# Expert layer of a hybrid decoder step: all eight gate/up k tiles split in two parts, expert weights in one array, scatter ahead of a wait

## The edit

The eighth k tile of gate and up is split like the others: `SPLIT` is 8, the copy `x_raw` and the unsplit product go, and the rounded and remainder parts of weights and x grow by one tile. The host joins gate, up and down of an expert in one array, row by row of the partitions, and one transfer of 2 MB brings gate and up. GpSimd issues the scatter of a block before it waits for the scatter of the block before. Since the parts of x are larger, some buffers move (`h2_buf`, `sh_actT`, `ffn_sum`, `bcg2`, the rows of x1 and of the shared expert that are read again at the end).

```diff
-SPLIT = 7
+SPLIT = 8
 PARTS = ((0, 4), (4, SPLIT))
...
-        x_raw = region(PROJ0 + 4 * D, 2, KT - SPLIT, T)
...
-                gate = w_exp_gate[0, bass.ds(e, 1)].rearrange("a (p k) f -> (a p) k f", k=KT)
-                up = w_exp_up[0, bass.ds(e, 1)].rearrange("a (p k) f -> (a p) k f", k=KT)
-                sp.dma_start(w_gu[b][:, 0], gate).then_inc(s_wgu[b], 16)
-                sp.dma_start(w_gu[b][:, 1], up).then_inc(s_wgu[b], 16)
+                sp.dma_start(w_gu[b].rearrange("p n k f -> p (n k f)"), w_exp[bass.ds(e, 1), :, 0:W_COLS[0]].rearrange("a p n -> (a p) n")).then_inc(s_wgu[b], 16)
...
-                down = w_exp_down[0, bass.ds(e, 1)].rearrange("a (p k) d -> (a p) k d", k=FK)
-                sp.dma_start(w_dn[b % RING], down).then_inc(s_wdn[b % RING], 16)
...
+                sp.dma_start(w_dn[b % RING].rearrange("p k d -> p (k d)"),
+                             w_exp[bass.ds(e, 1), :, W_COLS[0]:W_COLS[0] + W_COLS[1]].rearrange("a p n -> (a p) n")).then_inc(s_wdn[b % RING], 16)
...
+                    scatter(i * U + b, b)
                     if b:
                         g.wait_ge(s_ys[b - 1], 16 * i + 16)
                     elif not is_first:
                         g.wait_ge(s_ys[U - 1], 16 * i)
                     g.sem_inc(s_free, 1)
-                    scatter(i * U + b, b)
...
                 a.activation(xT_hi[:, b % 2], xT_ps[:, 0:SPLIT], ACT.Copy).then_inc(s_xth, 1)
-                a.activation(x_raw[:, b % 2], xT_ps[:, SPLIT:KT], ACT.Copy).then_inc(s_xth, 1)
...
-                        pe.matmul(out, x_lo, gu_hi[r][:, :, k], start=False, stop=False)
-                for k in range(SPLIT, KT):
-                    o = pe.matmul(out, x_raw[:, b % 2, k - SPLIT], w_gu[q][:, :, k], start=False, stop=(k == KT - 1))
+                        o = pe.matmul(out, x_lo, gu_hi[r][:, :, k], start=False, stop=(k == KT - 1))
...
+    arrays["in_w_exp"] = np.concatenate([np.asarray(inputs[name]).reshape(E, P, -1) for name in experts], axis=2)
```

More of the change, by code:

```diff
@@ L173, in hybrid_step @@
                 norm_post_mix, norm_pre_ffn, norm_post_ffn, w_in, gla_gate_up, gla_gate_bias, ret_norm_w,
-                ret_norm_b, gla_norm_w, w_out, w_router, router_bias, w_exp_gate, w_exp_up, w_exp_down, w_sh_gate,
-                w_sh_up, w_sh_down, consts, y_prompt, y_sample, ret_p, gla_p, ret_s, gla_s, mod_rows, h2_rows, expert_rows, kept_rows):
+                ret_norm_b, gla_norm_w, w_out, w_router, router_bias, w_sh_gate, w_sh_up, w_sh_down, w_exp, consts, y_prompt, y_sample, ret_p, gla_p, ret_s, gla_s, mod_rows, h2_rows, expert_rows, kept_rows):
     ctx = ExitStack()
@@ L297, in hybrid_step @@
         shared = region(PROJ0 + 5 * D, NT, D)
-        x_raw = region(PROJ0 + 4 * D, 2, KT - SPLIT, T)
         HB0 = XT0 + 4 * SPLIT * T
-        h2_buf = region(HB0, 2, D)
+        h2_buf = region(XT0 + 28 * T, 2, D)
+        assert XT0 + 28 * T + 2 * D <= PROJ0 + PT * IN_W + C_GV and 24 * T + FK * NS <= 28 * T
         w_sh = region(MOD0, KT, 2 * FF)
@@ L336, in hybrid_step @@
         sh_silu = region(XT0 + NT * FF, 2, FF)
-        sh_actT = [region(HB0 + 2 * D + t * FF, FK, P) for t in range(PT)] + [region(HB0 - 2 * T, FK, NS)]
-        assert HB0 + 2 * D + PT * FF <= WORK0 and (NT + 2) * FF <= HB0 - XT0
+        sh_actT = [region(at + t % 2 * FF, FK, P) for t, at in enumerate(2 * [HB0 + 2 * D] + 2 * [WORK0 + 10 * D])] + [region(XT0 + 24 * T, FK, NS)]
+        assert HB0 + 2 * D + 2 * FF <= WORK0 and (NT + 2) * FF <= HB0 - XT0
         chunk_at = sb("chunk_at", [P, MAXC])
@@ L349, in hybrid_step @@
         ranks_high = [region(a, 2, D) for a in (ST0 + W_COLS[0], MOD0, MOD0 + 2 * D, _consts["dret"][0], HB0)]
-        ffn_sum = [region(a, D) for a in (HB0 + 2 * D, POS0, _consts["dret_s"][0], WORK0, ST0)]
-        assert HB0 + 3 * D <= WORK0 and POS0 + D <= XT0
+        ffn_sum = [region(WORK0 + 10 * D, 2, HT0 + 4 * D - WORK0 - 10 * D)[:, :, 0:512]] + \
+                  [region(a, 2, 512) for a in (POS0, _consts["dret_s"][0], WORK0, ST0)]
+        assert POS0 + D <= XT0
         sq2 = region(WORK0 + 8 * D, D)
-        bcg2 = [region(WORK0 + W_COLS[0] + W_COLS[1] + 2 * SPLIT * FF, D), region(HT0 + 2 * SPLIT * FF, D)]
-        assert WORK0 + W_COLS[0] + W_COLS[1] + 2 * SPLIT * FF + D <= HT0 and HT0 + 2 * SPLIT * FF + D <= ST0
+        bcg2 = [region(PROJ0 + 4 * D, D), region(PROJ0 + 9 * D, D)]
+        x1_again = [x1[:, t] for t in range(PT)] + [region(WORK0 + 9 * D, D)]
+        shared_again = [shared[:, t] for t in range(PT)] + [region(HT0 + 3 * D, D)]
         ps = ctx.enter_context(nc.psum_tensor("ps", [P, 8, 512], F32))
@@ L657, in _, with kept @@
                 store_h2(t)
-            def kept(first, buf):
+            def kept(first, buf, sample):
                 yield kept_rows[first:first + SEQ, :].rearrange("(t p) d -> p t d", p=P), buf[:, 0:PT]
-                yield kept_rows[first + SEQ:first + N, :], buf[0:NS, PT]
+                yield kept_rows[first + SEQ:first + N, :], sample[0:NS]
             def load_gate_up(j, b, wait):
@@ L679, in load_down @@
                     sp.wait_ge(s_dlo, j - RING + 1)
-                down = w_exp_down[0, bass.ds(e, 1)].rearrange("a (p k) d -> (a p) k d", k=FK)
-                sp.dma_start(w_dn[b % RING], down).then_inc(s_wdn[b % RING], 16)
-            for rows, buf in kept(0, x1):
+                sp.dma_start(w_dn[b % RING].rearrange("p k d -> p (k d)"),
+                             w_exp[bass.ds(e, 1), :, W_COLS[0]:W_COLS[0] + W_COLS[1]].rearrange("a p n -> (a p) n")).then_inc(s_wdn[b % RING], 16)
+            for rows, buf in kept(0, x1, x1[:, PT]):
                 sp.dma_start(rows, buf).then_inc(s_mst, 16)
             sp.wait_ge(s_wo, NT + 1)
-            for n, w in enumerate((w_exp_gate, w_exp_up)):
-                sp.dma_start(w_gu[0][:, n], w[0, 0:1].rearrange("a (p k) f -> (a p) k f", k=KT)).then_inc(s_wgu[0], 16)
-            sp.dma_start(w_dn[0], w_exp_down[0, 0:1].rearrange("a (p k) d -> (a p) k d", k=FK)).then_inc(s_wdn[0], 16)
+            sp.dma_start(w_gu[0].rearrange("p n k f -> p (n k f)"), w_exp[0, :, 0:W_COLS[0]]).then_inc(s_wgu[0], 16)
+            sp.dma_start(w_dn[0].rearrange("p k d -> p (k d)"), w_exp[0, :, W_COLS[0]:W_COLS[0] + W_COLS[1]]).then_inc(s_wdn[0], 16)
             sp.wait_ge(s_tab, 1)
@@ L695, in _ @@
             sp.wait_ge(s_sye, NT)
-            for rows, buf in kept(N, shared):
+            for rows, buf in kept(N, shared, shared[:, PT]):
                 sp.dma_start(rows, buf).then_inc(s_mst, 16)
@@ L726, in _ @@
             sp.wait_ge(s_gu, last * U + 4)
-            for rows, buf in kept(N, shared):
+            for rows, buf in kept(N, shared, shared_again[PT]):
                 sp.dma_start(buf, rows).then_inc(s_bcg, 16)
@@ L739, in _ @@
                 if n == 1:
-                    for rows, buf in kept(0, x1):
+                    for rows, buf in kept(0, x1, x1_again[PT]):
                         sp.dma_start(buf, rows).then_inc(s_fx, 16)
@@ L1062, in gate_up_high @@
             def gate_up_high(j, b, part, turns):
-                a.wait_ge(s_wgu[b % U], 32 * turns)
+                a.wait_ge(s_wgu[b % U], 16 * turns)
                 if not (isinstance(j, int) and j < RING):
@@ L1088, in _ @@
             shared_out(3)
-            a.wait_ge(s_mst, 32 + 32)
             x_high(0, 0)
@@ L1596, in x_low @@
             def x_low(j, b):
-                v.wait_ge(s_xth, j * 2 + 2)
+                v.wait_ge(s_xth, j + 1)
                 v.tensor_tensor(xT_lo[:, b % 2], xT_ps[:, 0:SPLIT], xT_hi[:, b % 2].bitcast(F32), ALU.subtract).then_inc(s_xtl, 1)
@@ L1645, in turn, with halves @@
                             low_ranks(t)
+            def halves(row):
+                return row.rearrange("p (c n) -> p c n", c=2)
             def low_ranks(t):
@@ L1650, in low_ranks @@
                 step(v.tensor_tensor(y[:, 0:2], y[:, 0:2], y[:, 2:4], ALU.add))
-                mark(v.tensor_tensor(ffn_sum[t][0:R], y[:, 0], y[:, 1], ALU.add), s_add, t + 1)
+                mark(v.tensor_tensor(ffn_sum[t][0:R], halves(y[:, 0]), halves(y[:, 1]), ALU.add), s_add, t + 1)
             def middle_ranks(t, done):
                 R, y, to = ROWS[t], ranks_mid[t][0:ROWS[t]], ffn_sum[t][0:ROWS[t]]
-                step(v.tensor_tensor(to, to, shared[0:R, t], ALU.add))
+                step(v.tensor_tensor(to, to, halves(shared_again[t][0:R]), ALU.add))
                 v.wait_ge(s_yb[t], 32)
                 step(v.tensor_tensor(y[:, 0], y[:, 0], y[:, 1], ALU.add))
-                mark(v.tensor_tensor(to, to, y[:, 0], ALU.add), s_add, done)
+                mark(v.tensor_tensor(to, to, halves(y[:, 0]), ALU.add), s_add, done)
             def high_ranks(n, t):
@@ L1663, in high_ranks @@
                 step(v.tensor_tensor(y[:, 0], y[:, 0], y[:, 1], ALU.add))
-                mark(v.tensor_tensor(y[:, 0], y[:, 0], ffn_sum[t][0:R], ALU.add), s_add, 2 * NT + n + 1)
```

(10 more changed lines are left out.)

## What the kernel has to compute

```python
def _swiglu(x, wg, wu, wd):
    return (jax.nn.silu(x @ wg) * (x @ wu)) @ wd

def _routed_experts(xf, idx, wts, w_gate, w_up, w_down):
    # assignments sorted by expert into blocks; buf_tok, buf_w, block_e as sorted
    ...
    xb = x_pad[buf_tok].reshape(n_blocks, MOE_BLOCK, d)

    def run_block(args):
        xblk, e = args
        return _swiglu(xblk, w_gate[e], w_up[e], w_down[e])

    yb = lax.map(run_block, (xb, block_e)).reshape(p, d)
    yb = yb * buf_w[:, None].astype(yb.dtype)
    return jax.ops.segment_sum(yb, buf_tok, num_segments=n + 1)[:n]
```

## The kernel as it stood

| | |
|---|---|
| time, median of 3 runs | 1243.53 us (1238.63 to 1255.51) |
| profiled execution: time, span | 1254.75 us, 1252.9 us |
| busy share of the span: PE, PEld | 90%, 65% |
| DVE, ACT, POOL | 72%, 51%, 15% |
| DMA over the span | 339.86 MB, mean 271 GB/s |
| chain that ended last | PE 43%, DMA 34%, DVE 13%, ACT 5% |
| of it the down weights' transfers | 28% |
| us from issue to landing, median: gate, up, down | 10.9, 20.2, 15.2 |

### Its profile

The page is one execution under the profiler, slowest core; times in us unless marked ns, Lnnn a source line. Parts: engine busy times, 40 slices in busy tenths (PEclk is TensorE's granted clock), DMA queues, the critical chain, the costliest instruction groups (busy, mean ns, idle before and its releaser), DMA issues.

```text
span 1252.9 us, 18496 instructions
## 1 busy us (share of the span) xinstructions
PE 1128.3 (90%) x6006; PEld 820.5 (65%) x6006; DVE 902.3 (72%) x1306; ACT 638.5 (51%) x763; POOL 184.1 (15%) x185
## 2 busy tenths in 40 slices
PE   5889999989889998889999999999999999999800
PEld 0689999865354444457777777777777777777500
DVE  0732453266564668658988999889999888899878
ACT  1432222232222123247878877787777777777401
POOL 0200000000110010022222222212222222222002
PEclk8799999999779998989999999999999999999855
DMA  9422221243866224189999999999999999998996
GB/s 371 172 83 91 84 83 53 75 141 114 331 240 212 74 76 185 56 308 372 386 388 391 384 381 384 383 390 380 377 379 384 379 383 375 374 378 317 351 350 216
DMA packets 87091, 339.86 MB, mean 271 GB/s; under 512 B 12466, under 2 KB 36034, under 8 KB 59155
## 3 DMA queue, kind: packets, MB, share of 16 engines
q1 hardware_dynamic: 70676, 301.68, 65.4%
q0 software_dynamic: 16384, 37.78, 8.6%
HBM read 317.52 MB, written 42.86 MB: 288 GB/s over the span
## 4 chain that ended last, share of the span: by engine, by line
PE 43%; DMA 34%; DVE 13%; ACT 5%; SPq 2%; issue 2%; POOL 0%; DVEq 0%; POOLq 0%; ACTq 0%
DMA arena<-in_w_exp_down 28%; PE ps L1758 12%; DVE down_lo L1588 4%; PE ps L1987 4%; PE ps L2178 4%; ACT down_hi L1073 4%; PE ps L2157 3%; DMA arena<-in_w_ada 2%; PE ps L2158 2%; PE ps L2159 2%; PE ps L1751 2%; PE ps L2025 1%; PE ps L2161 1%; PE ps L2145 1%; DMA arena<-expert_rows 1%
## 5 line engine op out<-in xcount | busy, mean ns | idle before, releaser
L1593 DVE TENSOR_TENSOR gu_lo<-w_gu,gu_hi 128x2048 fp32r<-128x2048 f32 (+1 forms) x128 | 258.7, 2022 | 5.9 <-ACT gu_hi L1067 1.1
L1067 ACT ACTIVATE gu_hi<-w_gu 128x2048 fp32r<-128x2048 f32 (+1 forms) x128 | 217.9, 1702 | 0.0
L1588 DVE TENSOR_TENSOR down_lo<-arena,down_hi 128x2048 fp32r<-128x2048 f32 x64 | 146.7, 2293 | 58.8 <-ACT down_hi L1073 58.8
L2157 PE MATMUL ps<-gu_hi,xT_hi 128*112 128x512 f32 x448 | 182.7, 408 | 3.8 <-DVE xT_lo L1598 2.5
L2158 PE MATMUL ps<-gu_lo,xT_hi 128*112 128x512 f32 x448 | 177.8, 397 | 0.0
L2159 PE MATMUL ps<-gu_hi,xT_lo 128*112 128x512 f32 x448 | 177.4, 396 | 0.0
L1073 ACT ACTIVATE down_hi<-arena 128x2048 fp32r<-128x2048 f32 x64 | 122.7, 1917 | 64.7 <-DMA arena<-in_w_exp_down 59.8
L798 POOL DMA_INDIRECT expert_rows<-arena,row_idx x64 | 69.1, 1079 | 358.6 <-ACT arena L1112 340.9
L1758 PE MATMUL ps<-w_hi,hT_hi 128*128 128x300 f32 x384 | 117.1, 305 | 3.3 <-DVE w_lo L1156 3.3
L1758 PE MATMUL ps<-w_lo,hT_hi 128*128 128x300 f32 x384 | 116.6, 304 | 0.0
L1758 PE MATMUL ps<-w_hi,hT_lo 128*128 128x300 f32 x384 | 116.6, 304 | 0.0
(11 more groups left out here) (294 smaller groups left out, 1920.2 us busy)
## 6 DMA issues: line engine op xcount, KB each, us to landing
w_gu<-in_w_exp_gate SPq DMA_DIRECT2D x64, 1024.0 KB, 10.9
w_gu<-in_w_exp_up SPq DMA_DIRECT2D x64, 1024.0 KB, 20.2
arena<-in_w_exp_down SPq DMA_DIRECT2D x64, 1024.0 KB, 15.2
arena<-in_w_ada SPq DMA_DIRECT2D x24, 1024.0 KB, 9.0
arena<-in_w_in SPq DMA_DIRECT2D x12, 1200.0 KB, 5.6
arena<-expert_rows SPq DMA_DIRECT2D x9, 1024.0 KB, 13.5
arena<-expert_rows SPq DMA_DIRECT2D x4, 2048.0 KB, 13.3
arena<-in_x_prompt SPq DMA_DIRECT2D x8, 512.0 KB, 8.8
```

The costliest lines, as they stand in the source:

```text
L1067: a.activation(gu_hi[b % RING][:, :, ks], w_gu[b % U][:, :, ks], ACT.Copy).then_inc(s_ghi, 1)
L1588: v.tensor_tensor(down_lo[:, :, :], w_dn[b % RING], down_hi[:, :, :].bitcast(F32), ALU.subtract).then_inc(s_dlo, 1)
L1593: v.tensor_tensor(gu_lo[b % U][:, :, ks], w_gu[b % U][:, :, ks], gu_hi[b % RING][:, :, ks].bitcast(F32), ALU.subtract).then_inc(s_glo, 1)
L2157: pe.matmul(out, x_hi, gu_hi[r][:, :, k], start=(k == 0), stop=False)
```

## Timing with the edit

The kernel now needs 1.5% more time.

The changed kernel takes 1266.77 us (median of 10 runs, 1253.42 to 1270.6) against 1249.53 us of the kernel before in the same runs (10 runs, 1238.63 to 1259.9). The ratio is 1.0147, 95% interval 1.009 to 1.0203: slower by 1.5%, where 0.4% faster was forecast.

The account below looks back on a forecast made before the run. The prediction took a full DMA at 380 GB/s, beside a fully busy TensorE, to bound the expert loop. It counted about half of TensorE's 11 us: 1243.5 - 5.5 = 1238 us, range 1222 to 1254.

Parts of the forecast that it names:

- the DMA bounds the loop, beside TensorE: Expert loop: down transfers take 15.2 of 19.65 us per two blocks, DMA full at 380 GB/s, TensorE busy all 60.00 us.
- the joined transfer can only leave the rate or raise it: Gate and up loads: joining shortens a block only as far as the rate rises above 380 GB/s; otherwise nothing is gained.
- the earlier scatter costs nothing: GpSimd's scatter in the expert loop: issuing it earlier was claimed to cost nothing visible on the chain of waits.
- TensorE's 0.17 us a block: Eighth k tile in the expert loop: three rounded products take 0.69 us against 0.86 unrounded, gaining 0.17 us a block.
- the 11 us: TensorE's gain of 0.17 us a block over the 64 expert blocks, 0.9% at best; about half was counted.
- VectorE as the strongest way to the other side: Expert loop: nearly full VectorE delays the down remainder and next down transfer, 0.4 us a block, 25 us, 1269 us; slower 0.08.
- its wait ahead of the down remainder: VectorE in the expert loop: its 1.13 us wait was claimed able to absorb about 0.7 us of added work a block.

## Review

### Why the prediction was wrong

The main cause: the expert loop waits for the DMA, and the change lowered the rate of a DMA that was already busy throughout. Gate and up in one transfer are read in packets of 16 KB instead of 8, and together with the scatter issued early this stretches the slow part of every block. The changed kernel with the same 2 MB transfer in 8 KB packets took 1.0009 (0.9982 to 1.0036) of the time before, against 1.0147. Between 620 and 1120 us the rate fell from 382 to 374 GB/s at a DMA share of 1.02 and 1.01; a block grew from 9.86 to 10.08 us and the loop from 624.3 to 633.8 us.

- **That the DMA bounds the loop, beside TensorE: right.** One round of down transfer, rounding, remainder and next issue still ends each block; it went from 19.65 to 20.23 us for two blocks, and the transfer in it from 15.2 to 15.8. But 380 GB/s was not the most that the DMA gives in this loop: with the scatter put back behind the wait and the 16 KB packets kept, it moved 384 GB/s from 900 to 960 us, TensorE was busy for all 60.00 us, and a block took 9.6 us.
- **That the joined transfer can only leave the rate or raise it: this step failed.** The forecast bounded the gain by "the rate rises above 380 GB/s" and named no way in which the rate could fall; it fell to 374. With one transfer of 2 MB in 16 KB packets, from one contiguous array, the kernel took 1.0108 of the time before; with the same 2 MB in one transfer but 8 KB packets 1.0009; with two transfers out of the joined array 1.0027. So, with the scatter early, it is the size of the packets, not the number of transfers and not the layout.
- **That the earlier scatter costs nothing: failed as well, beside the 16 KB packets; how much it costs is not settled.** With the scatter put back behind the wait the changed kernel took 0.9987 (0.9894 to 1.008) of the time before, and its loop 624.7 instead of 633.8 us; with 16 KB packets and the early scatter, but seven split tiles, 1.0185 (1.0129 to 1.0241); with 16 KB packets and the late scatter and seven tiles 1.0062 (1.0027 to 1.0098). But in the profiles of the last two the loop took 633.0 and 632.4 us, against 624.3 before: with seven tiles the long packets lengthened it without the early scatter too, there by waits for gathered rows (11.6 us between 600 and 1150 us). With 8 KB packets the early scatter is nearly harmless (1.0009 to 1.0036). A part of what remains lies behind the loop: in the nine profiles of kernels that gather all rows, the time from the last transpose of x to the end is 84.3 to 86.7 us with the late scatter (three kernels) and 88.5 to 89.6 with the early one (six kernels, one of them with seven split tiles and so without the moved buffers). Why is argued from the code only: the last loads wait for GpSimd's release of the result buffers, which now follows the scatter.
- **How the two act together.** GpSimd's queue holds gather and scatter, in packets of 4 KB. Beside 16 KB packets of 611 ns, instead of 309, the gather landed after 11.9 us instead of 8.7 and the scatter after 9.9 instead of 7.9, and a packet of this queue began in 0.84 of the quarters of a us instead of 0.65. The Trainium skill's page "DMA: Bandwidth & Descriptors", section "Queues, rings and completion order", says that each engine takes turns between the queues packet by packet; by that rule a packet of the gather waits longer behind each longer packet, and the trace agrees as far as the landings of 11.9 and 9.9 us show it. Its packet may be several descriptors, which no run here shows. The length of the packets alone does not make the late landing: with 16 KB packets and the late scatter the gather landed after 8.6 us (eight split tiles) and 9.5 us (seven). There the weights did not queue up either: the down transfer landed 6.7 and 7.1 us after its issue, against 15.7 with the change.
- **What the longer gather costs.** While the gather's rows come in, the weights come slower: with the gather cut off, packets of 16 KB took 612 ns in the mean instead of 694, and the loop fell from 633.8 to 606.5 us. (The 8 KB packets of the down weights took longer there, 444 instead of 358 ns, at the start of each transfer, but TensorE did not wait for them.) The slow stretch grew from 4.58 to 5.57 us a block, at 336 and 334 GB/s beside 421 and 424 in the rest; this is the whole growth of the block, and the part of it with a gather or scatter packet under way grew from 3.3 to 5.1 us. Why a gather slows the other packets stays open.
- **TensorE's 0.17 us a block: right in size, worth little while the scatter is early.** The tile took 0.70 instead of 0.86 us. With the loads as before and the split and the early scatter kept, the loop was 622.1 instead of 624.3 us, 2.2 of the 11 us, since the DMA held it. With the gather cut off TensorE was busy 499.90 of 500 us, at 9.62 us a block, and with the scatter put back it came to 9.6 us a block between the stalls.
- **VectorE as the strongest way to the other side: wrong.** It came to 471.53 of 500 us, from 449.55, and its wait ahead of the down remainder fell from 49.6 to 26.1 us between 600 and 1150 us, so it took up its new work inside that wait, as forecast. But with gate and up in two transfers it was busier, 481.40 us, and the kernel took 1.0027 (0.9989 to 1.0064) of the time before. The direction of the rival was right, its cause was not.

The profiled executions differ by 11.5 us (1254.75 and 1266.21), 9.5 of it in the loop and 2.5 behind it; the medians differ by 17. The rest is within the interval of the ratio and was not traced. Also open is why the gather slows the weights less when the scatter waits; that the two meet in one queue is a reading that the landings suggest, not one that a run isolates.

### What to carry to other kernels

Where the DMA is full, look at its rate stretch by stretch before changing the form of a transfer: the same bytes in fewer, longer packets can be slower beside the short packets of another queue: here the gather landed after 11.9 instead of 8.7 us, and the rate fell from 382 to 374 GB/s. Undo a bundled change by parts and in pairs, and compare the loops as well as the whole times; here the early scatter cost nothing in the loop beside 8 KB packets (622.1 to 624.1 us, against 624.3 before), and the long packets without it gave loops of 624.7 and of 632.4 us. A gain on an engine that stands beside a full DMA is worth what the DMA lets through, 2 us out of 11 here.

### What was not expected of the hardware

- In the fast stretch 16 KB packets are as quick as 8 KB packets (611 against 2 x 309 ns), so longer packets gain nothing there either.
- A gather of 576 x 8 / 64 = 72 rows of 4 KB a block on average makes most of the slow stretch (336 against 421 GB/s in all; an 8 KB packet takes 309 ns at best and 425 at the 90th percentile), and the scatter of as many rows does not: with the gather cut off and the scatter kept, 16 KB packets took 611 ns at the 10th and at the 90th percentile, while TensorE, VectorE and ScalarE were all busier than before.
- The Trainium skill's page "DMA: Bandwidth & Descriptors", section "Rules for kernel authors", advises to coalesce many small transfers into one large one. Here transfers were 1 MB already, and joining two of them brought no gain (1.0009 with 8 KB packets) and, with the 16 KB packets that come with it, beside the early scatter a loss (1.0108).
